# Norms of a two-layer hybrid block: sums of squares in columns, and three output tiles of the next projection per channel tile

## The chip, the cores and the metric

One core of a Trainium2 chip runs the whole forward pass in one launch. The metric is the device time of the launch in microseconds, lower being better. Engines: TensorE (PE; PEld are its weight loads), VectorE (DVE), ScalarE (ACT), GpSimd (POOL), and SyncE (SP), which issues most of the DMAs. TensorE has two clock levels, 1.2 and 2.4 GHz; a "granted clock" of 0.50 is the lower one and 1.00 the full one.

## The reference

Two layers over 256 latent tokens and a prefix of 256 context tokens, model width 1024, float32. What matters here is the norm that stands ahead of each projection: twice per layer, so four times in all.

```python
def rms_norm(x, g):
    xf = x.astype(jnp.float32)
    y = xf * lax.rsqrt(jnp.mean(xf * xf, axis=-1, keepdims=True) + RMS_EPS)
    return (y * g.astype(jnp.float32)).astype(x.dtype)

def modulate(h, shift, scale):
    return h * (1.0 + scale) + shift

for layer in range(DEPTH):
    ...
    hc = modulate(rms_norm(cs, p["g_norm1"]), mod_c[0], mod_c[1])
    hx = modulate(rms_norm(x, p["g_norm1"]), mod_x[0], mod_x[1])
    zr_c, zm_c, zf_c, zg_c = jnp.split(hc @ p["w_in"], IN_SPLITS, axis=-1)
    zr_x, zm_x, zf_x, zg_x = jnp.split(hx @ p["w_in"], IN_SPLITS, axis=-1)
    ...
    hx2 = modulate(rms_norm(x_mid, p["g_norm2"]), mod_x[3], mod_x[4])
    x_new = x_mid + mod_x[5] * swiglu(hx2, p["w_ffn_in"], p["w_ffn_out"])
    ...
```

## The kernel before

**Layout.** The token stream stays on the chip as `X`, [128 channels, 8 channel tiles (`DT`), 512 tokens (`TOK`)]: channels lie on partitions, tokens in columns, context first. In the last layer's second norm only the 256 latent tokens are left (`t0 = 256`, so `n = 256`).

**Precision.** Products of projections run in three passes: each float32 operand is cut into a high part of fewer bits and the rest, and `product3` (L366 to L370) adds high x high, high x low and low x high in PSUM. The high part of a weight tile is made by ScalarE (`make_high`, L329), the low part by VectorE from it (`make_low`, L332). Matmuls of plain float32 operands, such as those of the sums, leave two records each in the trace.

**Weights.** A load brings 1 MB into one of three slots of `RING`, by SyncE's DMA queue; a chunk is one output tile of 128 columns, eight channel tiles deep, and two chunks lie in a load. Cut chunks live in `W_high` and `W_low`, three deep (`CHUNKS = 3`). Chunk c needs the buffer of chunk c - 3, so its high part waits until the products of that one are done (`high`, `used`). `high_ahead` and `low_ahead` cut the first three chunks of the next stage's weights already in the norm; the next stage then skips these (`early`).

**Stages.** The kernel is a row of stages (`stage()`, a block with one program per engine); an engine begins a stage only once all have ended the last. The order is written by hand and kept by semaphores (`squares`, `sums`, `scaled`, `gate_ready`, `h_ready`, `evacuated` and others); `x.mark(instruction)` counts one up, `x.count(engine)` counts without an instruction.

**The norm stage** (`norm`, L567) has two halves. First half: ScalarE squares the eight channel tiles (L577); TensorE multiplies each by the all-ones matrix `ones`, which leaves the sum over channels on all 128 partitions (L591, bank 0, [128, n]); VectorE takes the mean (L608) and the reciprocal (L610); ScalarE the root (L580), whose table is loaded before. Meanwhile ScalarE makes the high parts of three chunks and VectorE their low parts. Second half, over 16 cells (8 channel tiles x 2 segments of 256 tokens; 8 cells where n is 256): VectorE multiplies by scale and inverse (L618), ScalarE adds the shift and rounds to the high part (L584), VectorE makes the low part three cells behind (L625); every third cell's low part is GpSimd's (L635, L637). As soon as both segments of channel tile k are there, TensorE adds its three products to output tile 0 of the next projection, in bank 0. In the first norm of a layer SyncE also saves both parts of H to DRAM (L646).

**The next stage** is `project_rwkv` (15 output tiles) or `ffn_in` (44). TensorE begins with output tile 1, whose weights are already cut, while ScalarE takes tile 0 out of PSUM and cuts chunk 3, and VectorE does its part of both. In `project_rwkv` VectorE's order is L693, L696 (neighbouring tokens mixed in), then the low part of chunk 3; in `ffn_in` the low part of chunk 3 comes first.

Of the kernel before, what the change touches and what calls it, by code (L numbers as in the profile page):

```python
# [179 lines left out]
def build_in(ctx, nc, ins, out):  # L180
# [383 lines left out]
        Signal.end_stage()  # L564


    def norm(scale, shift, t0, ahead, save=False):  # L567
        n = TOK - t0
        sq = carve(WORK, 0, DT, TOK)
        rms = carve(WORK, DT * TOK, TOK)  # L570
        segs = [s for s in range(2) if s * CTX >= t0]
        cells = [(k, s) for k in range(DT) for s in segs]
        with stage() as block:
            @block.scalar
            def _(act):
                for k in range(DT):
                    squares.mark(nc.scalar.activation(sq[:, k, t0:], X[:, k, t0:], ACT.Square))  # L577
                ahead.high_ahead(act)
                act.wait_ge(*dve_sig(2))
                inverse_rms.mark(nc.scalar.activation(rms[:, t0:], rms[:, t0:], ACT.Sqrt))  # L580
                for i, (k, s) in enumerate(cells):
                    a, b = s * CTX, (s + 1) * CTX
                    act.wait_ge(*scaled(i + 1))
                    gate_ready.mark(nc.scalar.activation(HS[0][:, k, a:b], sq[:, k, a:b], ACT.Identity, bias=shift[:, k, s:s + 1]))  # L584


            @block.tensor
            def _(pe):
                for k in range(DT):
                    pe.wait_ge(*squares(k + 1))  # L590
                    last = nc.tensor.matmul(BANK[:, 0, 0:n], ones[:], sq[:, k, t0:], start=(k == 0), stop=(k == DT - 1))  # L591
                sums.mark(last)

                w0 = ahead.part(0, 0), ahead.part(1, 0)
                pe.wait_ge(*low_ready(1))
                for k in range(DT):
                    i = len(segs) * (k + 1)
                    pe.wait_ge(*gate_ready(i))
                    pe.wait_ge(*h_ready(i - i // 3))
                    if i // 3:  # L600
                        pe.wait_ge(*evacuated(i // 3))
                    product3(BANK[:, 0, 0:n], [x[:, k] for x in w0], [x[:, k, t0:] for x in HS], k == 0, k == DT - 1)

            @block.vector
            def _(dve):
                ahead.low_ahead(dve)
                dve.wait_ge(*sums(1))
                dve_sig.mark(nc.vector.tensor_scalar(rms[:, t0:], BANK[:, 0, 0:n], 1.0 / D, RMS_EPS, ALU.mult, ALU.add))  # L608
                dve.wait_ge(*dve_sig(1))
                dve_sig.mark(nc.vector.reciprocal(rms[:, t0:], rms[:, t0:]))  # L610
                dve.wait_ge(*inverse_rms(1))
                LAG = 3
                lows = [i for i in range(len(cells)) if i % 3 != 2]
                for i in range(len(cells) + LAG):
                    if i < len(cells):
                        k, s = cells[i]
                        a, b = s * CTX, (s + 1) * CTX
                        scaled.mark(nc.vector.scalar_tensor_tensor(sq[:, k, a:b], X[:, k, a:b], scale[:, k, s:s + 1],  # L618
                                                                   rms[:, a:b], ALU.mult, ALU.mult))
                    if i >= LAG and i - LAG in lows:  # L620

                        k, s = cells[i - LAG]
                        a, b = s * CTX, (s + 1) * CTX
                        dve.wait_ge(*gate_ready(i - LAG + 1))
                        h_ready.mark(nc.vector.scalar_tensor_tensor(HS[1][:, k, a:b], sq[:, k, a:b], shift[:, k, s:s + 1],  # L625
                                                                    HS[0][:, k, a:b].bitcast(FP32), ALU.add, ALU.subtract))
# [30 lines left out]
    def project_rwkv(l, w):  # L657
        with stage() as block:
# [4 lines left out]

            @block.tensor
            def _(pe):
                product.count(pe)
                for m in range(1, Z_TILES):
                    wm = w.arrived(pe, m)
                    if m >= 4:
                        pe.wait_ge(*evacuated(m - 3))  # L670
                    for k in range(DT):
                        last = product3(BANK[:, m % 4], [x[:, k] for x in wm], [x[:, k] for x in HS], k == 0, k == DT - 1)
                    product.mark(last)
# [1232 lines left out]
    def ffn_in(l, t0, w, ahead):  # L1906
        n = TOK - t0
        tile = lambda u: FTMP[:, u % 2, 0:n]
        with stage() as block:  # L1909
# [3 lines left out]

            @block.tensor
            def _(pe):
                pe_sig.count(pe)
                for u in range(FT):
                    for g in range(2):
                        if u + g == 0:
                            continue  # L1920
                        wm = w.arrived(pe, 2 * u + g)
                        if u >= 2:
# [82 lines left out]
    for l in range(DEPTH):  # L2005
        t0 = CTX if l == DEPTH - 1 else 0
        w_rwkv = rwkv_weights(l)
        modulation(l, w_modulation, w_rwkv)
        norm(scale_1, mod[:, 0], 0, w_rwkv, save=True)
        project_rwkv(l, w_rwkv)  # L2010
        features()
        scan(l < DEPTH - 1)
# [7 lines left out]
        merge(l, t0, w_merge, w_out)  # L2020
        w_ffn_in, w_ffn_out = ffn_in_weights(l), ffn_out_weights(l)
        project_out(l, t0, w_out, w_ffn_in)
        norm(scale_2, mod[:, 3], t0, w_ffn_in)
        ffn_in(l, t0, w_ffn_in, w_ffn_out)
        w_modulation = modulation_weights(l + 1) if l + 1 < DEPTH else None
        ffn_out(l, t0, w_ffn_out, w_modulation)
# [40 lines left out]
```

## Time and profile before

| | us |
|---|---|
| median of 3 runs | 2599.65 |
| lowest and highest | 2588.39, 2602.11 |
| the profiled execution | 2587.97 |
| its span, first to last instruction | 2586.1 |
| mean granted clock of TensorE | 0.932 |

| engine | busy us | share of the span |
|---|---|---|
| TensorE, matmuls | 2244.5 | 87% |
| TensorE, weight loads | 1706.8 | 66% |
| VectorE | 1341.7 | 52% |
| ScalarE | 919.7 | 36% |
| GpSimd | 364.2 | 14% |

The four norms run at 103.1 to 133.6, 1092.2 to 1122.7, 1573.4 to 1603.9 and 2364.3 to 2383.5 us from the span's start. A share of busy time is a mean over stages with different limits, so what a norm costs is read in its own stretch. "Busy" for TensorE contains the latency of each matmul: a product of 512 columns is drawn 0.40 us long at the full clock, while products follow one another every 0.23.

### The profile page before, as it was taken

The page shows a single profiled execution, that of the slowest core. Times are in us where ns is not written, and L with a number is a line of the kernel's source. Part 1 is how long each engine was busy: PE and PEld are TensorE (multiplying, and loading weights), DVE is VectorE, ACT ScalarE, POOL GpSimd, SP SyncE. Part 2 cuts the span into 40 slices and gives each one's busy share as a digit, 9 for nine tenths or more (in the row PEclk, how much of TensorE's full clock was granted, in tenths as well). Part 3 has the DMA queues.
Part 4 walks back from the last instruction along what each step waited for, and adds up shares of the span by engine and source line. Part 5 has one row for each costly group of instructions (what it writes and reads, how often), then busy time and mean ns, then how long its engine had stood idle before and what let it go on. Part 6 is the DMA issues. An engine that isn't in the chain of part 4 may idle for free. (4 is left out here: it accounts for less than half of the span.)

```text
span 2586.1 us, 47543 instructions
## 1 busy us (share of the span) xinstructions
PE 2244.5 (87%) x19733; PEld 1706.8 (66%) x19733; DVE 1341.7 (52%) x2028; ACT 919.7 (36%) x1597; POOL 364.2 (14%) x461
## 2 busy tenths in 40 slices
PE   6896788879998999889999987958888798997998
PEld 2383677743256888668887834827777534997998
DVE  5747767762373333353332266487766535454544
ACT  4623444423042222232222165234433223343442
POOL 1102433300300001010000011033323021010000
PEclk9998999989699999899999988979999878998999
DMA  8630000020011333113232285100000301463543
GB/s 290 210 138 1 2 0 2 0 109 19 0 34 59 98 94 102 65 66 98 98 98 98 82 282 199 61 1 1 0 1 1 126 1 37 143 190 114 179 164 131
DMA packets 157292, 219.44 MB, mean 85 GB/s; under 512 B 6814, under 2 KB 123768, under 8 KB 156128
## 3 DMA queue, kind: packets, MB, share of 16 engines
q1 hardware_dynamic: 155648, 215.74, 25.0%
q8 instruction: 102, 1.67, 0.3%
q0 software_dynamic: 1504, 1.71, 0.2%
q14 instruction: 38, 0.31, 0.0%
HBM read 208.00 MB, written 9.44 MB: 84 GB/s over the span
## 5 line engine op out<-in xcount | busy, mean ns | idle before, releaser
L332 DVE TENSOR_TENSOR W_low<-RING,W_high 128x1024 fp32r<-128x1024 f32 x364 | 444.9, 1231 | 483.8 <-ACT W_high L329 483.0
L329 ACT ACTIVATE W_high<-RING 128x1024 fp32r<-128x1024 f32 x364 | 380.0, 1053 | 662.7 <-PE BANK L370 614.2
L368 PE MATMUL BANK<-H_high,W_high 128*128 128x512 f32 (+2 forms) x1472 | 526.9, 358 | 76.9 <-ACT H_high L584 35.5
L369 PE MATMUL BANK<-H_low,W_high 128*128 128x512 f32 (+2 forms) x1472 | 520.4, 354 | 0.0
L370 PE MATMUL BANK<-H_high,W_low 128*128 128x512 f32 (+2 forms) x1472 | 520.0, 353 | 0.0
L368 PEld LDWEIGHTS BANK<-H_high,W_high 128*128 128x128 f32 (+1 forms) x1472 | 283.5, 193 | 131.5 <-issue 51.5
L370 PEld LDWEIGHTS BANK<-H_high,W_low 128*128 128x128 f32 (+1 forms) x1472 | 283.7, 193 | 38.3
L369 PEld LDWEIGHTS BANK<-H_low,W_high 128*128 128x128 f32 (+1 forms) x1472 | 284.3, 193 | 36.8 <-issue 1.1
L1160 PE MATMUL BANK<-RING,WORK 64*64 64x64 f32 x4096 | 170.9, 224 | 48.5 <-DVE RING L1098 31.7
L1160 PEld LDWEIGHTS BANK<-RING,WORK 64*64 64x64 f32 x4096 | 149.1, 139 | 61.7 <-issue 61.5
L973 POOL TENSOR_TENSOR WORK<-WORK,masks 128x256 f32<-128x256 f32 x160 | 120.3, 763 | 155.4 <-PE BANK L1160 151.8
L368 PE MATMUL BANK<-hidden_high,W_high 128*128 128x512 f32 (+1 forms) x352 | 120.3, 342 | 12.0 <-PEq L1909 12.0
L1114 DVE TENSOR_TENSOR RING<-RING,BANK 128x512 f32<-128x512 f32 x128 | 85.6, 685 | 83.6 <-PE BANK L1160 83.0
L1160 PE MATMUL BANK<-RING 64*64 64x128 f32 (+1 forms) x1536 | 79.5, 263 | 53.7 <-DVE RING L1075 53.7
L370 PE MATMUL BANK<-hidden_high,W_low 128*128 128x512 f32 (+1 forms) x352 | 119.5, 340 | 0.0
L369 PE MATMUL BANK<-hidden_low,W_high 128*128 128x512 f32 (+1 forms) x352 | 118.9, 338 | 0.0
L1027 ACT ACTIVATE WORK<-BANK 128x256 f32<-128x256 f32 (+1 forms) x160 | 56.4, 362 | 172.6 <-PE BANK L1160 165.4
L1160 PEld LDWEIGHTS BANK<-RING 64*64 64x64 f32 x1536 | 75.1, 140 | 56.6 <-issue 55.7
L1160 PE MATMUL BANK<-WORK,RING 64*64 64x64 f32 x2560 | 109.0, 226 | 3.7 <-issue 1.0
L1847 POOL TENSOR_TENSOR merge_tiles<-merge_tiles 128x512 f32<-128x512 f32 (+1 forms) x32 | 33.8, 1065 | 476.9 <-DVE merge_tiles L1829 476.9
L1160 PEld LDWEIGHTS BANK<-WORK,RING 64*64 64x64 f32 x2560 | 94.8, 140 | 8.0 <-issue 6.7
L368 PE MATMUL BANK<-W_high,silu_c_high 128*2 128x512 f32 x192 | 78.0, 406 | 19.0 <-DVE W_low L332 13.7
(268 smaller groups left out, 3454.4 us busy)
## 6 DMA issues: line engine op xcount, KB each, us to landing
RING<-w_mod_dram SPq DMA_DIRECT2D x48, 1024.0 KB, 5.1
RING<-w_in_dram SPq DMA_DIRECT2D x46, 1024.0 KB, 5.3
RING<-w_ffn_in_dram SPq DMA_DIRECT2D x44, 1024.0 KB, 5.0
RING<-w_ffn_out_dram SPq DMA_DIRECT2D x22, 1024.0 KB, 4.8
RING<-w_out_dram SPq DMA_DIRECT2D x8, 1024.0 KB, 5.1
h_high<-H_high SPq DMA_DIRECT2D x2, 2048.0 KB, 6.4
h_low<-H_low SPq DMA_DIRECT2D x2, 2048.0 KB, 11.9
H_high<-h_high SPq DMA_DIRECT2D x2, 2048.0 KB, 10.8
```

Source lines behind the costliest of these rows:

```text
L329: high_ready.mark(nc.scalar.activation(self.part(0, c), self.raw(c), ACT.Copy))
L332: low_ready.mark(nc.vector.tensor_tensor(self.part(1, c), self.raw(c), self.part(0, c).bitcast(FP32), ALU.subtract))
L368: nc.tensor.matmul(out, w[0], x[0], start=start, stop=False)
L369: nc.tensor.matmul(out, w[0], x[1], start=False, stop=False)
L370: return nc.tensor.matmul(out, w[1], x[0], start=False, stop=stop)
L973: s_lm[d].mark(nc.gpsimd.tensor_tensor(LM[d], LTS[d], lanes(level_mask(d, l)), ALU.mult))
L1027: s_x1_out[d].mark(nc.scalar.activation(X1[d][:, :, cols], pairs(4 * d + B_L, 0)[:, :, cols], ACT.Copy))
L1114: s_t[d].mark(nc.vector.tensor_tensor(T2[d].rearrange("p q j t -> p (q j t)"), T2[d].rearrange("p q j t -> p (q j t)"), BANK[:, 4 * d + B_ ...
L1160: last = nc.tensor.matmul(BANK[rows, bank, at + j * width:at + (j + 1) * width], lhs(j)[rows], rhs(j)[rows], start=True, stop=True)
L1847: pool_sig.mark(nc.gpsimd.tensor_tensor(total(m), total(m), gate(u), ALU.add))
```

## The change

In `norm`: ScalarE makes the three high parts ahead of its squares, and squares only four of the eight channel tiles; VectorE squares the other four with a multiplication. TensorE's sums swap the operands: a tile of 128 tokens of squares is the stationary operand and one column of `ones` the moving one, so that the sum of each token comes out as one value on the token's own partition, [128, 4] for 512 tokens. Mean, reciprocal and root work on this small array; a root of one column ahead of the wait loads the table. TensorE then spreads the inverse back over all partitions, as [128, n] in bank 4, with the inverse as a stationary operand of step zero and the identity as the moving one, and VectorE's cells read it there. The products of the second half go to three output tiles, in three banks, rather than to one. VectorE makes the third low part only after the reciprocal. In `project_rwkv` and `ffn_in` TensorE counts three tiles as done at the start and begins with the fourth.

```diff
-    def norm(scale, shift, t0, ahead, save=False):
+    def norm(scale, shift, t0, ahead, banks, save=False):
...
-        rms = carve(WORK, DT * TOK, TOK)
+        inverse = carve(WORK, DT * TOK, 4)
+        table = carve(WORK, DT * TOK + 4, 1)
...
+        tiles = range(t0 // P, 4)
+        SUMS, RMS = 3, 4
+        ACT_SQUARES = DT // 2
         with stage() as block:
             @block.scalar
             def _(act):
-                for k in range(DT):
+                ahead.high_ahead(act)
+                for k in range(ACT_SQUARES):
                     squares.mark(nc.scalar.activation(sq[:, k, t0:], X[:, k, t0:], ACT.Square))
-                ahead.high_ahead(act)
+
+                nc.scalar.activation(table, ones[:, 0:1], ACT.Sqrt)
                 act.wait_ge(*dve_sig(2))
-                inverse_rms.mark(nc.scalar.activation(rms[:, t0:], rms[:, t0:], ACT.Sqrt))
+                inverse_rms.mark(nc.scalar.activation(inverse[:, tiles.start:], inverse[:, tiles.start:], ACT.Sqrt))
...
             @block.tensor
             def _(pe):
-                for k in range(DT):
-                    pe.wait_ge(*squares(k + 1))
-                    last = nc.tensor.matmul(BANK[:, 0, 0:n], ones[:], sq[:, k, t0:], start=(k == 0), stop=(k == DT - 1))
+                done = [0, 0]
+                for i in range(DT):
+                    k = i // 2 + i % 2 * ACT_SQUARES
+                    done[i % 2] += 1
+                    pe.wait_ge(*(first_cut if i % 2 else squares)(done[i % 2]))
+                    for t in tiles:
+                        last = nc.tensor.matmul(BANK[:, SUMS, t:t + 1], sq[:, k, t * P:(t + 1) * P], ones[:, 0:1],
+                                                start=(i == 0 and t == tiles.start), stop=(i == DT - 1 and t == 3))
                 sums.mark(last)
-
-                w0 = ahead.part(0, 0), ahead.part(1, 0)
-                pe.wait_ge(*low_ready(1))
+                pe.wait_ge(*inverse_rms(1))
+                for t in tiles:
+                    last = nc.tensor.matmul(BANK[:, RMS, t * P:(t + 1) * P], inverse[:, t:t + 1].to_broadcast([P, P]), ident[:], start=True, stop=True)
+                merged.mark(last)
+
+                weights = [(ahead.part(0, c), ahead.part(1, c)) for c in range(CHUNKS)]
+                pe.wait_ge(*low_ready(CHUNKS))
...
-                    product3(BANK[:, 0, 0:n], [x[:, k] for x in w0], [x[:, k, t0:] for x in HS], k == 0, k == DT - 1)
+                    for w, bank in zip(weights, banks):
+                        product3(BANK[:, bank, 0:n], [x[:, k] for x in w], [x[:, k, t0:] for x in HS], k == 0, k == DT - 1)
...
             @block.vector
             def _(dve):
-                ahead.low_ahead(dve)
-                dve.wait_ge(*sums(1))
-                dve_sig.mark(nc.vector.tensor_scalar(rms[:, t0:], BANK[:, 0, 0:n], 1.0 / D, RMS_EPS, ALU.mult, ALU.add))
-                dve.wait_ge(*dve_sig(1))
-                dve_sig.mark(nc.vector.reciprocal(rms[:, t0:], rms[:, t0:]))
-                dve.wait_ge(*inverse_rms(1))
+                for k in range(ACT_SQUARES, DT):
+                    first_cut.mark(nc.vector.tensor_tensor(sq[:, k, t0:], X[:, k, t0:], X[:, k, t0:], ALU.mult))
+                for c in range(CHUNKS):
+                    if c == CHUNKS - 1:
+                        dve.wait_ge(*sums(1))
+                        dve_sig.mark(nc.vector.tensor_scalar(inverse[:, tiles.start:], BANK[:, SUMS, tiles.start:4], 1.0 / D, RMS_EPS, ALU.mult, ALU.add))
+                        dve.wait_ge(*dve_sig(1))
+                        dve_sig.mark(nc.vector.reciprocal(inverse[:, tiles.start:], inverse[:, tiles.start:]))
+                    dve.wait_ge(*high_ready(c + 1))
+                    ahead.make_low(c)
+                dve.wait_ge(*merged(1))
...
-                                                                   rms[:, a:b], ALU.mult, ALU.mult))
+                                                                   BANK[:, RMS, a:b], ALU.mult, ALU.mult))
...
-                product.count(pe)
-                for m in range(1, Z_TILES):
+                for m in range(CHUNKS):
+                    product.count(pe)
+                for m in range(CHUNKS, Z_TILES):
...
-                pe_sig.count(pe)
+                for c in range(CHUNKS):
+                    (product if c % 2 else pe_sig).count(pe)
...
-                        if u + g == 0:
+                        if 2 * u + g < CHUNKS:
                             continue
...
-        norm(scale_1, mod[:, 0], 0, w_rwkv, save=True)
+        norm(scale_1, mod[:, 0], 0, w_rwkv, (0, 1, 2), save=True)
...
-        norm(scale_2, mod[:, 3], t0, w_ffn_in)
+        norm(scale_2, mod[:, 3], t0, w_ffn_in, (0, 2, 1))
```

## Rows read from the trace of the kernel before

**Rows 1.** Windows by stage: length, busy us (instructions) of each engine, granted clock, DMA.

```profile
103.00:117.40 14.40, 8.82 (x16) 3.61 (x16) 7.54 (x5) 9.00 (x13) 0.00 (x0) 0.88 0.04 15
117.40:133.50 16.10, 10.03 (x24) 5.70 (x24) 13.58 (x27) 7.61 (x17) 9.52 (x10) 0.68 0.04 16
133.50:215.00 81.50, 76.42 (x336) 63.00 (x336) 38.43 (x43) 23.62 (x29) 2.36 (x4) 0.99 0.31 107
...
1092.20:1106.50 14.30, 8.83 (x16) 3.55 (x16) 7.54 (x5) 8.99 (x13) 0.00 (x0) 0.79 0.00 1
...
2373.80:2383.40 9.60, 6.64 (x24) 5.49 (x24) 6.96 (x14) 3.79 (x9) 3.75 (x4) 0.50 0.00 0
2383.40:2510.00 126.60, 124.27 (x1032) 124.09 (x1032) 67.39 (x86) 59.10 (x88) 0.00 (x0) 1.00 0.55 184
```

**Rows 2.** Timeline, first norm: start us, duration us, engine, line, operation, count, idle before.

```profile
102.17 0.17 DVE L561 TENSOR_SCALAR scale<-mod 128x16 f32<-128x16 f32 x1
...
103.13 4.26 ACT L577 ACTIVATE WORK<-X 128x512 f32<-128x512 f32 x8 [1.75 <-PEq L482]
103.82 8.82 PE L591 MATMUL BANK<-WORK,ones 128*128 128x512 f32 x16 [1.98 <-ACT WORK L577]
...
107.31 2.93 ACT L329 ACTIVATE W_high<-RING 128x1024 fp32r<-128x1024 f32 x3
...
112.68 0.69 DVE L608 TENSOR_SCALAR WORK<-BANK 128x512 f32<-128x512 f32 x1 [0.80 <-PE BANK L591]
113.40 3.35 DVE L610 RECIPROCAL WORK<-WORK 128x512 f32<-128x512 f32 x1
116.79 0.63 ACT L580 ACTIVATE WORK<-WORK 128x512 f32<-128x512 f32 x1 [5.25 <-DVE WORK L610]
117.45 1.67 DVE L618 SCALAR_TENSOR_TENSOR WORK<-X,scale,WORK 128x256 f32<-128x256 f32 x4 [0.70 <-ACT WORK L580]
```

**Rows 3.** One window of 1 us in the same stretch.

```profile
104.00:105.00 1.00, 1.00 (x2) 0.48 (x3) 0.00 (x0) 1.00 (x3) 0.00 (x0) 0.50 0.02 8
```

**Rows 4.** Groups by shape, weight loads: busy us, mean ns, idle before.

```profile
L370 PEld LDWEIGHTS BANK<-W_high,silu_c_low 128*2 128x2 f32 x192 | 16.4, 86 | 29.9 <-issue 12.3
...
L1704 PEld LDWEIGHTS BANK<-WORK 128*128 128x128 f32 x96 | 18.3, 190 | 2.5
```

**Rows 5.** Timeline: small transposes, a stream of 64-column loads, 256-column products.

```profile
100.69 0.32 PEld L520 LDWEIGHTS BANK<-ident,WORK 2*128 2x128 f32 x4 [0.46 <-issue]
...
401.12 1.94 PEld L1259 LDWEIGHTS BANK<-WORK 128*64 128x64 f32 x32
...
2381.79 0.41 PE L369 MATMUL BANK<-H_low,W_high 128*128 128x256 f32 x1
2382.00 0.41 PE L370 MATMUL BANK<-H_high,W_low 128*128 128x256 f32 x1
```

**Rows 6.** Timeline, first norm's products, and the next stage's start.

```profile
120.59 0.77 PE L368 MATMUL BANK<-H_high,W_high 128*128 128x512 f32 x1 [7.95 <-ACT H_high L584]
...
132.72 0.40 PE L370 MATMUL BANK<-H_high,W_low 128*128 128x512 f32 x1
...
133.59 0.47 PE L368 MATMUL BANK<-H_high,W_high 128*128 128x512 f32 x1 [0.48 <-PEq L573]
```

**Rows 7.** Timeline, cutting the fourth weight tile, after norms 1 and 2.

```profile
135.74 1.22 DVE L332 TENSOR_TENSOR W_low<-RING,W_high 128x1024 fp32r<-128x1024 f32 x1
...
1122.69 1.06 ACT L329 ACTIVATE W_high<-RING 128x1024 fp32r<-128x1024 f32 x1 [3.33 <-PEq L160]
...
1123.78 1.23 DVE L332 TENSOR_TENSOR W_low<-RING,W_high 128x1024 fp32r<-128x1024 f32 x1 [3.64 <-ACT W_high L329]
```

**Rows 8.** Timeline, the fourth norm (256 tokens).

```profile
2364.25 2.56 ACT L577 ACTIVATE WORK<-X 128x256 f32<-128x256 f32 x8 [8.20 <-PEq L1865]
...
2373.89 1.67 DVE L618 SCALAR_TENSOR_TENSOR WORK<-X,scale,WORK 128x256 f32<-128x256 f32 x4 [0.48 <-ACT WORK L580]
...
2376.10 0.55 PE L368 MATMUL BANK<-H_high,W_high 128*128 128x256 f32 x1 [7.66 <-ACT H_high L584]
```

## The prediction

> **What bounds the kernel now.** I read the windows by stage first [rows 1]. In the projections TensorE is never free: 336 matmuls are 76.4 us of the 81.5 after the first norm, 1032 are 124.3 of 126.6 after the fourth, at the full clock. The four norms are the holes between them. Each has two halves. In the first (14.4 us at 512 tokens) TensorE has 16 records, and VectorE and ScalarE take turns; in the second (16.1 us) TensorE has 24 products of 0.23 us (5.5 us at the full clock) and VectorE is busy 13.6 us: it makes the cells, and it is the bound. The second and the third norm repeat the first to 0.02 us, so one is read and counted three times; the fourth has 256 tokens. Everything after a norm waits for it, so a microsecond there is one of the span.
>
> The timeline of the first half [rows 2] reads as a chain: eight squares on ScalarE from 103.13 (0.53 apart); TensorE 0.69 behind them until 112.64; then 0.69 for the mean, 3.35 for the reciprocal of 512 columns, 0.63 for the root; the first cell at 117.45. I call that moment S; it is 14.32 after the stage's start, and 9.64 after it in the fourth norm [rows 8]. From S, the first product starts 3.14 later [rows 6], the last at 132.72, and the next stage's first matmul at 133.59 (S + 16.14).
>
> **The change, part by part. First half.**
>
> ScalarE's order. The three high halves of the weights, 2.93 us [rows 2], now stand ahead of the squares, and TensorE's first group waits for ScalarE's first square. In the kernel before they lay beside TensorE's work and cost nothing. What queues behind that wait is all of the sums. So TensorE starts at 103.13 + 2.93 + 0.69 = 106.75 instead of 103.82. VectorE's four squares (nearest row: 0.69 for 512 columns, L608) are done by then, and its first two low halves after them, 1.2 us each, fit before the sums. Halving the squares thus buys nothing: both engines end before TensorE does.
>
> The sums. Eight matmuls of 512 columns by `ones` (16 records; each float32 matmul leaves two) become 32 matmuls with a 128-column stationary tile of squares and one moving column: 64 records, each with a load of its own. The trace has no such record. A load of two columns takes 86 ns, one of 128 float32 columns 190 [rows 4], so the columns themselves cost 104 ns. The stream of 64-column loads runs at 1.94 / 32 = 0.061 us each, which doubled is 0.12 [rows 5]; and the 1032 records after the fourth norm, with 128-column loads, run at 0.120 each at the full clock [rows 1]. At the lower clock such records stand 0.213 apart [rows 5], 2381.79 to 2382.00. From below there is only the transposes' row: four loads in 0.32, at most 0.08 each [rows 5]. I take the loads as the price, since the row of 190 ns is of this very shape and type.
>
> The Trainium skill, page "TensorE: Matmul & The Clock Gate", section "LDWEIGHTS (loading the stationary operand)", speaks against this edit: a load costs its columns divided by 1.2 GHz, however little is then streamed. The rows agree at the full clock (104 ns against its 107). By its figure alone the 64 loads would be an estimated 6.8 us, and the first half about 1 us shorter than before, not longer.
>
> Which clock? TensorE is idle from 101.8 in both kernels; in the trace the clock was down to 0.50 in 104 to 105 [rows 3], two microseconds after that. Now the idle time lasts until 106.75, so the sums start at the lower level. Before, about four 512-column records went by until it rose (16 x 0.43 + 0.3 would be 7.1; the group took 8.82, and each slow record adds 0.43). But those streamed columns all the time. The new ones stream a single column between loads, and in the fourth norm even products that made TensorE 6.64 us busy out of 9.6 left the clock at 0.50 [rows 1]. I take the lower level for the whole of the sums: 64 x 0.213 = 13.6, against 8.8 before.
>
> From the sums to the cells. On [128, 4] the mean and the reciprocal cost 0.21 each with their hop (0.17 for 16 columns [rows 2]) and the root 0.25 instead of 4.67 in all: this is the true gain. Added are the last record's latency, 0.3 (0.77 for a product whose slow pitch is 0.43 [rows 6]), and four matmuls that spread the result: 8 records, 1.7 + 0.3 at the lower clock. The dummy root only fixes where the table is loaded. VectorE's third low half, 1.2 us, lies beside this.
>
> Sum of the first half: 2.93 + 0.69 + 13.63 + 0.3 + 0.42 + 0.25 + 2.0 = 20.2 after the start, against 14.32: **+5.9**, three times, 17.7. Fourth norm: two token tiles, 32 + 4 records: 2.93 + 0.5 + 6.82 + 0.3 + 0.42 + 0.25 + 1.15 = 12.4 against 9.64: **+2.7**. Together +20.4.
>
> **Second half.** Reading the inverse from PSUM instead of SBUF may change the 0.47 us of a cell a little; it costs nothing as TensorE is now last. It has 72 products instead of 24: 72 x 0.2275 (76.42 / 336 [rows 1]) = 16.4, plus 2.0 for a slow start (3.5 us in the trace, where the group's window had a mean clock of 0.68). Then the stage change, 0.64 from the end of 132.72's product to 133.59 [rows 6]. Removed from the next stage: two tiles of 24 products, 10.9. But those two tiles were the cover for cutting the fourth weight tile: ScalarE and VectorE begin it at the stage's start, and VectorE delivers it at 136.96, 3.4 after the start, or 2.3 after the start of the FFN stage [rows 7]. TensorE now stands idle for it, some 4 us with the stage change, and may come back slow: 0 to 1.75, I take 0.9.
>
> From S to tile 3, before: 16.1 + 10.9 = 27.0. After: 3.14 + 16.4 + 2.0 + 0.64 + 3.4 + 0.9 = 26.5 (-0.5) ahead of the RWKV projection, twice; 25.4 (-1.6) ahead of the FFN. Fourth norm: before 9.6 + 48 x 0.12 + 0.2 = 15.6; after 2.2 [rows 8] + 72 x 0.12 + 2.2 (its clock stayed low throughout) + 0.64 + 2.3 + 0.7 = 16.7 (+1.1). Together -1.5. So the three tiles per channel, which look like the large gain, only refill a hole that then opens 3 us later in the next stage.
>
> The DMA queues: the saves of H and the next loads leave at the same points of their stages; the fourth load is wanted a tile later than it lands in both. No change.
>
> **Total: +20.4 - 1.5 = +19.** The profiled execution took 2587.97 us (span 2586.1), 11.7 below the median of the three runs, 2599.65. On the median the forecast is 2618; on the profiled level 2607.
>
> **The rivals.**
>
> A, the forecast: lower clock and full loads during the sums. +19, between +12 (records at 0.19, later stages starting at the full clock) and +25 (0.23, slow restarts everywhere).
>
> B, the clock rises during the sums as it did before. Then 18 records at 0.213 and 46 at 0.12 make 9.4, the spreading loses 0.75, and a norm's first half is +0.8 (fourth +0.8): total +2, between -6 and +9. It ends on the other side of my forecast: no change. Its place is TensorE between 106.75 and 120, its price is 4.3 us a norm, and it decides where the clock rises before half of the 64 records are through. For it: the loads keep TensorE busy. Against it: almost nothing streams. The same skill page (section "What's actually happening") says only that the clock follows how busy TensorE has been, not whether a stream of loads counts.
>
> C, faster: the loads cost what those of the small transposes do (0.08, mostly the full clock). Sums 5.1, spreading 1.2: the first half is 10.9, -3.4 each and -1.9; total -14, and -21 if the products too then start at the full clock. Against it stands the 190 ns row.
>
> D, the change doesn't do what it says: the third tile is not fed in time, or the stage's idle is not there. Since cells come every 1.7 us or so and nine products need 2.05, TensorE is the slower; I give this nothing of its own, its effect is inside the ranges.
>
> **How the numbers follow.** A 0.53, B 0.35, C 0.12. The low run of before, 2588.39, shows that the level itself may lie 11 lower; the range runs from B on that level, 2590, to A's upper half on the median, 2629, and leaves out C and the ends. A measurement of this kernel can tell about 0.5% (13 us) from no change. Slower by more than that: nine tenths of A, 0.47. Within: the rest of A, most of B, a fifth of C: 0.41. Faster: 0.12.
>
> **What would show it.** Right: 64 records of L591's successor 0.21 apart at a clock of 0.50; VectorE's first cell 20 us after the stage's start; TensorE without gaps from S + 3.1 for 18 us; then an idle time of 3 to 4 us that ends with the low half L332. Wrong: a clock of 1.00 in the sums, or records below 0.1 apart (C); a next stage that starts without that idle time.

## The result, and the profile after

The changed kernel took 2625.1 us (median of four runs, 2621.69 to 2626.26); the kernel before took 2596.31 (median of four runs, 2588.39 to 2602.11). The ratio is 1.0119, with a 95% interval from 1.0097 to 1.014: the change costs 28.8 us. The profiled execution took 2621.69 us, 33.7 more than that of before; its span is 2619.9.

The sums, the cells and the start of the next stage, in the first norm. This is the timeline of the changed kernel (start us, duration us, engine, line, operation, count; in brackets the idle time before it and what ended it):

```profile
103.58 2.95 ACT L329 ACTIVATE W_high<-RING 128x1024 fp32r<-128x1024 f32 x3 [1.75 <-PEq L482]
103.61 2.50 DVE L622 TENSOR_TENSOR WORK<-X 128x512 f32<-128x512 f32 x4 [0.31 <-PEq L482]
...
106.44 2.17 ACT L582 ACTIVATE WORK<-X 128x512 f32<-128x512 f32 x4
107.11 13.73 PEld L600 LDWEIGHTS BANK<-ones,WORK 128*128 128x128 f32 x64 [4.90 <-ACT WORK L582]
107.11 13.81 PE L600 MATMUL BANK<-ones,WORK 128*128 128x1 f32 x64 [4.82 <-ACT WORK L582]
...
120.96 0.16 DVE L626 TENSOR_SCALAR WORK<-BANK 128x4 f32<-128x4 f32 x1 [12.59 <-PE BANK L600]
...
121.62 2.07 PE L605 MATMUL BANK<-ident,WORK 128*128 128x128 f32 x8 [0.70 <-ACT WORK L586]
123.73 1.66 DVE L638 SCALAR_TENSOR_TENSOR WORK<-X,scale,BANK 128x256 f32<-128x256 f32 x4 [1.29 <-PE BANK L605]
...
126.72 0.76 PE L368 MATMUL BANK<-H_high,W_high 128*128 128x512 f32 x1 [3.02 <-ACT H_high L590]
...
131.97 0.40 PE L368 MATMUL BANK<-H_high,W_high 128*128 128x512 f32 x1
...
145.41 0.39 PE L370 MATMUL BANK<-H_high,W_low 128*128 128x512 f32 x1
149.67 0.80 PE L368 MATMUL BANK<-H_high,W_high 128*128 128x512 f32 x1 [3.87 <-DVE W_low L332]
```

Windows of the same stretch (length us, then busy us and instructions of PE, PEld, DVE, ACT and POOL, the granted clock, DMA share, GB/s):

```profile
103.00:105.00 2.00, 0.00 (x0) 0.00 (x0) 1.66 (x6) 1.42 (x2) 0.00 (x0) 0.91 0.58 206
105.00:109.00 4.00, 1.89 (x9) 1.89 (x10) 3.37 (x4) 3.98 (x7) 0.00 (x0) 0.50 0.00 0
109.00:120.00 11.00, 11.00 (x53) 11.00 (x53) 0.00 (x0) 1.12 (x2) 0.00 (x0) 0.50 0.00 0
120.00:127.00 7.00, 3.27 (x14) 2.92 (x14) 4.72 (x12) 2.42 (x7) 1.25 (x2) 0.50 0.00 0
127.00:132.00 5.00, 5.00 (x13) 3.84 (x13) 5.00 (x14) 3.75 (x8) 4.22 (x6) 0.50 0.02 3
132.00:146.00 14.00, 13.80 (x61) 11.05 (x59) 2.59 (x7) 1.42 (x3) 3.22 (x4) 1.00 0.71 300
146.00:150.00 4.00, 0.33 (x1) 0.33 (x2) 3.02 (x4) 3.77 (x6) 0.00 (x0) 0.88 0.68 206
150.00:156.00 6.00, 6.00 (x15) 4.65 (x15) 4.69 (x6) 0.90 (x1) 0.00 (x0) 0.51 0.69 216
```

Read them against [rows 1, 2, 6]. The sums, 8.82 us before, now take 13.81, 64 records 0.213 apart, and begin 3.5 us after the stage's start instead of 0.7, behind ScalarE's three high halves. In 109 to 120 TensorE and its weight load are busy all the time, yet the clock is 0.50, the lower of its two levels (1.2 GHz), until twelve products of 512 columns have gone by at 131.97. The small tail that was to be gained is there (0.16 for the mean, 0.18 for the reciprocal, 0.21 for the root, all on four columns), but the first cell comes 20.15 us after the stage's start instead of 14.32. At the other end stands the hole, 3.87 us until the low half of the fourth tile is there, and behind it a second slow stretch until 155.9.

Measured in the two traces (us). The first half is counted from ScalarE's first instruction to the first cell. "Together" is the change of the time from the norm's border to the border behind the next stage; a border is where all engines have come to the stage's end, 0.07 us before ScalarE's first instruction.

| norm | first half, before → after | second half and next stage, change | together |
|---|---|---|---|
| 1 | 14.32 → 20.15 | +1.9 | +7.7 |
| 2 | 14.33 → 20.16 | 0.0 | +5.8 |
| 3 | 14.32 → 20.16 | +0.7 | +6.5 |
| 4 | 9.64 → 12.24 | +2.2 | +4.8 |

That is 24.8 of the 33.7 us between the two profiled executions. The rest is elsewhere: 7.5 in the first of the two scans (280.8 to 288.4), -3.9 in the second modulation, 1.6 in the stage behind each of the two scans, the others 2.0 or less. (The expectation of the run "before again", below, counts 25.2 and 8.5 where these borders give 24.8 and 8.9.)

### The profile page after: what moved, and what is told of

It is laid out like the page before. It is cut to its first block and busy times, and to the rows that moved or that the text cites. A ratio compares the mean times of both kernels' runs of the same rounds, so it can differ in the third digit from the quotient of the medians.

```text
span 2619.9 us, 47931 instructions
## 1 busy us (share of the span) xinstructions
PE 2290.6 (87%) x19921; PEld 1768.8 (68%) x19921; DVE 1327.6 (51%) x2044; ACT 909.6 (35%) x1585; POOL 360.7 (14%) x461
## 5 line engine op out<-in xcount | busy, mean ns | idle before, releaser
L1181 PE MATMUL BANK<-RING,WORK 64*64 64x64 f32 x4096 | 173.5, 226 | 42.4 <-DVE RING L1119 28.8
## 6 DMA issues: line engine op xcount, KB each, us to landing
h_low<-H_low SPq DMA_DIRECT2D x2, 2048.0 KB, 10.9
```

The lines of the kernel that those rows point to most:

```text
L1181: last = nc.tensor.matmul(BANK[rows, bank, at + j * width:at + (j + 1) * width], lhs(j)[rows], rhs(j)[rows], start=True, stop=True)
```

## The experiments

Times are compared with the kernel before on the same chip. "Norm and next stage" stands for the last column of the table above, norm by norm, between the one profiled execution of each kernel and the first profiled one of the kernel before. It leaves out what other stages gain or lose, so it need not equal the change of the time.

**Half of the change each.** The first kernel keeps the norm of before and adds only the three tiles; the second has two tiles instead of three; the third has the column sums and one tile.

```diff
# e1: norm of before
-                w0 = ahead.part(0, 0), ahead.part(1, 0)
-                pe.wait_ge(*low_ready(1))
+                weights = [(ahead.part(0, c), ahead.part(1, c)) for c in range(len(banks))]
+                pe.wait_ge(*low_ready(len(banks)))
...
-                    product3(BANK[:, 0, 0:n], [x[:, k] for x in w0], [x[:, k, t0:] for x in HS], k == 0, k == DT - 1)
+                    for w, bank in zip(weights, banks):
+                        product3(BANK[:, bank, 0:n], [x[:, k] for x in w], [x[:, k, t0:] for x in HS], k == 0, k == DT - 1)
# e2: the same, with banks
+        norm(scale_1, mod[:, 0], 0, w_rwkv, (0, 1), save=True)
+        norm(scale_2, mod[:, 3], t0, w_ffn_in, (0, 2))
# e3: the changed kernel, with banks
+        norm(scale_1, mod[:, 0], 0, w_rwkv, (0,), save=True)
+        norm(scale_2, mod[:, 3], t0, w_ffn_in, (0,))
```

> The kernel before with the second half of the change alone: three output tiles per channel tile, the sums and the small operations as before. My account: the first cell still comes 14.3 us after the stage's start; TensorE then has 72 products without gaps, and the next stage opens a hole of about 4 us (2.9 before the FFN) that ends with the low half of the fourth weight tile, after which the clock is low for some microseconds. Norm and projection together -1 to +2 us per norm, 0 to +7 in all (time within 0.3% of before). Rival 1, the three tiles are what costs the changed kernel its 29 us: +20 us or more. Rival 2, they gain and the sums ate more than 29: -10 us or more.

Measured: 2596.57 us (ten runs) against 2591.82 (fifteen), +4.8, ratio 1.0023 [1.0008, 1.0038]. Norm and next stage: +0.9, -0.4, +3.3, +1.9, together +5.7. The three tiles bring nothing, even with the old sums.

> The kernel before with two output tiles per channel tile instead of one, all else as before. My account: 48 products (10.9 us at the full clock) fit beside the 13.6 us of the cells, and the third tile (5.5 us) still covers the 3.4 us in which the fourth weight tile is cut. No hole in the next stage, so each 512-token norm gains nearly a whole tile: -5 us each, -2.5 in the fourth, -18 us in all (ratio 0.993). Rival, any further tile in the norm only moves TensorE's idle time: within 4 us of before.

Measured: 2573.93 us (six runs), -17.9, ratio 0.9935 [0.9916, 0.9954]. Norm and next stage: -4.5, -4.3, -4.6, -1.9, together -15.4. The timelines of TensorE at the start of the next stage show why; first that of the three tiles, then that of the two:

```profile
142.90 0.80 PE L368 MATMUL BANK<-H_high,W_high 128*128 128x512 f32 x1 [3.87 <-DVE W_low L332]
```

```profile
135.12 0.47 PE L368 MATMUL BANK<-H_high,W_high 128*128 128x512 f32 x1 [0.60 <-PEq L573]
```

With two tiles the next stage begins with the third, which lies ready, and its 24 products are the cover under which the fourth is cut. With three, TensorE waits 3.87 us and comes back at the lower clock, for 5.5 us after the first norm and 6.1 after the third. The third tile moves 24 products (5.5 us) from behind the border to ahead of it, where they make the stage longer: beside VectorE's 13.6 us of cells there is room for 48 products (11 us at the full clock), not for 72 (16.4). With three tiles the first norm's stage is 5.8 us longer than before (+0.8 with two tiles), and its next stage 4.9 shorter (5.3 with two): the third tile costs 5 us, and the next stage gives back nothing for it.

> The changed kernel with one output tile per channel tile: the first half of the change alone. My account: the first cell comes 20.2 us after the stage's start (12.3 in the fourth norm), 5.8 and 2.6 us later than before, and the rest is as before: +20 us (ratio 1.008). Rival, the sums in columns cost nothing by themselves and the three tiles do the harm: within 5 us of before.

Measured: 2609.38 us (four runs), +17.6, ratio 1.0077 [1.0048, 1.0107]. The first cell comes 20.16 us after the start (12.24 in the fourth norm), as expected, and the time is near the expected +20. But norm and next stage give only +3.1, +3.3, +3.1, +1.4, together +10.9; much of the rest lies in the first scan, 7.4 us longer than in the first profile of before. With one tile the second half should have been that of before; it was 2.7 us shorter, since the sixteen cells took less time. That miss led to the run on the inverse's place, below.

**What holds the clock down.** The changed kernel with the squares ahead of the high halves, as before: the sums then start as early as they did in the kernel before.

```diff
# e4
-                ahead.high_ahead(act)
                 for k in range(ACT_SQUARES):
                     squares.mark(nc.scalar.activation(sq[:, k, t0:], X[:, k, t0:], ACT.Square))
+                ahead.high_ahead(act)
```

> The changed kernel with ScalarE's four squares ahead of the three high halves, as in the kernel before. My account: the order is worth its 2.9 us, since TensorE's first group waits for ScalarE's first square: the first cell comes 17.3 us after the start, -2.9 per norm against the changed kernel, about -12 us in all, and still 3 us later than before per norm. Rival, the second operand (VectorE's squares, or the high halves themselves) is late instead: the first cell at 19 to 20 us.

Measured: 2605.42 us (one run), 13.6 above before. The first cell comes 16.95, 16.14, 16.40 and 7.31 us after the start, 3.2, 4.0, 3.8 and 4.9 earlier than with the change: the 2.9 of the order, and some records at the full clock. Norm and next stage +5.8 against before, 19.0 less than with the change. Two stretches of its windows and the weight loads of the fourth norm:

```profile
104.00:105.00 1.00, 0.83 (x6) 0.83 (x6) 1.00 (x3) 1.00 (x3) 0.00 (x0) 0.80 0.05 16
105.00:106.00 1.00, 1.00 (x7) 1.00 (x6) 1.00 (x2) 1.00 (x3) 0.00 (x0) 0.50 0.00 0
106.00:117.00 11.00, 11.00 (x53) 11.00 (x54) 2.37 (x3) 4.00 (x5) 0.00 (x0) 0.50 0.00 0
2381.91:2383.40 1.49, 1.02 (x9) 1.02 (x10) 1.43 (x4) 1.49 (x5) 0.00 (x0) 1.00 0.00 0
2383.40:2384.90 1.50, 1.50 (x15) 1.50 (x14) 0.68 (x1) 1.50 (x2) 0.00 (x0) 0.94 0.00 0
2384.90:2387.00 2.10, 2.10 (x12) 2.10 (x11) 1.68 (x2) 2.08 (x3) 0.00 (x0) 0.50 0.00 0
```

```profile
2382.38 4.80 PEld L599 LDWEIGHTS BANK<-ones,WORK 128*128 128x128 f32 x32 [1.49 <-ACT WORK L581]
```

Here the sums begin at the full clock, and the clock falls in the midst of them, in the fourth norm after TensorE has done nothing but load for 2.3 us, at 0.12 us a record (the 1.49 us of idle time ahead of them may have a share in that). In the first norm it falls 0.4 us into the stream and does not come back in the 13.4 us that it takes. In the kernel before, sums of 512 columns that started at the same place saw the clock rise within their 8.8 us [rows 2, 3]. So this stream of loads neither held the clock nor raised it. The next run asks it the other way round: the same 64 loads, 128 moving columns instead of one.

```diff
# e5: 128 equal columns of sums, of which one is read
-  matmul(BANK[:, SUMS, t:t + 1], sq[:, k, t * P:(t + 1) * P], ones[:, 0:1],
+  matmul(BANK[:, SUMS, t * P:(t + 1) * P], sq[:, k, t * P:(t + 1) * P], ones[:],
-  dve ... BANK[:, SUMS, tiles.start:4]
+  dve ... BANK[:, SUMS].rearrange("p (t n) -> p t n", n=P)[:, tiles.start:, 0]
```

> The changed kernel with 128 moving columns of ones instead of one in the sums: the same 64 records and loads, 128 times the streaming, the same values. My account (the loads set the distance of the records at either clock, and streaming decides whether the clock rises): the clock comes back within the sums, about 18 records at 0.213 and 46 at 0.12, so the sums take 9 to 10 us instead of 13.5 and the first cell comes 15 to 16 us after the start instead of 20.1; about -4.5 us per norm against the changed kernel. Rival 1, the clock does not depend on what streams, only on TensorE having work: no change, 13.5 us. Rival 2, streaming adds to the loads: longer than 13.5 us.

Measured: 2602.51 us (one run), 8.1 above before; the first cell comes 14.60, 15.33, 14.99 and 9.92 us after the start; norm and next stage +3.4 against before, 21.4 less than with the change. The sums and their windows:

```profile
108.92 8.98 PEld L600 LDWEIGHTS BANK<-ones,WORK 128*128 128x128 f32 x64 [4.91 <-ACT WORK L582]
108.92 9.17 PE L600 MATMUL BANK<-ones,WORK 128*128 128x128 f32 x64 [4.82 <-ACT WORK L582]
```

```profile
108.92:112.60 3.68, 3.68 (x17) 3.68 (x18) 1.27 (x2) 2.99 (x5) 0.00 (x0) 0.50 0.00 0
112.60:118.00 5.40, 5.40 (x49) 5.30 (x48) 0.00 (x0) 0.00 (x0) 0.00 (x0) 0.99 0.00 0
```

128 times the streamed columns, and the sums end 4.6 us earlier. Seventeen records go by at 0.21; then the clock rises, and the other 47 stand 0.12 apart. In the other three norms it rises 5.3, 4.6 and 2.8 us into the sums. In both kernels the distance of the records is that of the loads, as the prediction had it; what the single column cost was the clock.

**The inverse in PSUM.** The kernel before, with one edit: the root is written to a bank, and the cells read it there.

```diff
# e6
+        RMS = 4
-                inverse_rms.mark(nc.scalar.activation(rms[:, t0:], rms[:, t0:], ACT.Sqrt))
+                inverse_rms.mark(nc.scalar.activation(BANK[:, RMS, t0:], rms[:, t0:], ACT.Sqrt))
...
-                                                                   rms[:, a:b], ALU.mult, ALU.mult))
+                                                                   BANK[:, RMS, a:b], ALU.mult, ALU.mult))
```

> The kernel before, with the root written to PSUM and read there by the cells; nothing else. In the changed kernel VectorE's cells took 0.48 us throughout, where before many took 0.6 to 0.96 beside GpSimd. My account: with one operand in PSUM VectorE and GpSimd no longer hold each other up, the second half is 2.7 us shorter per 512-token norm (13.6 us of VectorE become 10.9) and 1 to 1.3 in the fourth, -9 us in all (ratio 0.9965). Rival, the shorter cells come from something else in the change (TensorE's place, ScalarE's order): no change here.

Measured: 2580.57 us (seven runs) against 2594.41 (ten), -13.8, ratio 0.9951 [0.9936, 0.9967]; the norms are shorter by 2.9, 2.8, 2.9 and 1.35, together 9.9, and the next stages the same within 0.2. The cells on VectorE and GpSimd, first of the kernel before, then of this one:

```profile
119.44 0.48 DVE L618 SCALAR_TENSOR_TENSOR WORK<-X,scale,WORK 128x256 f32<-128x256 f32 x1
119.83 0.61 DVE L625 SCALAR_TENSOR_TENSOR H_low<-WORK,mod,H_high 128x256 fp32r<-128x256 f32 x1
120.37 1.36 DVE L618 SCALAR_TENSOR_TENSOR WORK<-X,scale,WORK 128x256 f32<-128x256 f32 x2
...
119.38 1.25 POOL L635 TENSOR_SCALAR WORK<-WORK,mod 128x256 f32<-128x256 f32 x1 [86.53 <-ACT H_high L584]
```

```profile
118.87 1.65 DVE L619 SCALAR_TENSOR_TENSOR WORK<-X,scale,BANK 128x256 f32<-128x256 f32 x4 [0.67 <-ACT BANK L581]
...
121.23 0.48 DVE L626 SCALAR_TENSOR_TENSOR H_low<-WORK,mod,H_high 128x256 fp32r<-128x256 f32 x1
121.63 0.86 DVE L619 SCALAR_TENSOR_TENSOR WORK<-X,scale,BANK 128x256 f32<-128x256 f32 x2
...
120.79 0.93 POOL L636 TENSOR_SCALAR WORK<-WORK,mod 128x256 f32<-128x256 f32 x1 [87.66 <-ACT H_high L585]
```

Two cells beside GpSimd's work took 1.36 and now take 0.86; GpSimd's own went from 1.25 to 0.93. The first four cells, before GpSimd has begun, take 1.67 [rows 2] and 1.65. So it is not that PSUM is quicker to read: two operands in SBUF made the two engines hold each other up. The Trainium skill, page "SBUF — State Buffer", section "SBUF: two separate sides", says this: VectorE and GpSimd share a pair of ports under an exclusive lock, and an operation of VectorE with two inputs in SBUF takes it against a GpSimd operation that reads SBUF. The trace agrees in the main, with 0.5 us for two cells, but not in every record. In this run the low parts still read two tiles of SBUF; those that follow a cell take 0.48 beside GpSimd's `TENSOR_SCALAR`, which takes 0.93. Only at a norm's end, where low parts follow one another directly, does one take 0.62 and GpSimd 1.26. Which engine waits, and for how long, these runs do not settle.

**Putting it together.** Two versions with two tiles, the inverse in PSUM and the squares ahead of the high halves; VectorE makes the third low part after the cells. In the first, the sums are eight one-pass matmuls, over squares rounded to fp32r (so this part is computed less exactly than in the reference), half of them made by VectorE; the mean is folded into the squares. In the second, reciprocal and root are also replaced by exp(-0.5 ln(mean + eps)) on ScalarE, which makes the third high part after the cells.

```diff
# e7, on top of e2 and e6
-                for k in range(DT):
-                    squares.mark(nc.scalar.activation(sq[:, k, t0:], X[:, k, t0:], ACT.Square))
+                for k in range(0, DT, 2):
+                    squares.mark(nc.scalar.activation(SQ_R[:, k, t0:], X[:, k, t0:], ACT.Square, scale=D ** -0.5))
...
+                for k in range(1, DT, 2):
+                    first_cut.mark(nc.vector.scalar_tensor_tensor(SQ_R[:, k, t0:], X[:, k, t0:], 1.0 / D, X[:, k, t0:], ALU.mult, ALU.mult))
...
-                    last = nc.tensor.matmul(BANK[:, 0, 0:n], ones[:], sq[:, k, t0:], ...)
+                    last = nc.tensor.matmul(BANK[:, SUMS, 0:n], ONES_R, SQ_R[:, k, t0:], ...)
# e8, on top of e7
-                dve_sig.mark(nc.vector.tensor_scalar(rms[:, t0:], BANK[:, SUMS, 0:n], RMS_EPS, None, ALU.add))
-                dve_sig.mark(nc.vector.reciprocal(rms[:, t0:], rms[:, t0:]))
-                inverse_rms.mark(nc.scalar.activation(BANK[:, RMS, t0:], rms[:, t0:], ACT.Sqrt))
+                act_sig.mark(nc.scalar.activation(rms[:, t0:], BANK[:, SUMS, 0:n], ACT.Ln, bias=eps[:]))
+                inverse_rms.mark(nc.scalar.activation(BANK[:, RMS, t0:], rms[:, t0:], ACT.Exp, scale=-0.5))
```

> The kernel before with what the runs so far speak for: two output tiles, the inverse in PSUM, squares shared by ScalarE and VectorE and scaled by 1/1024, and the sums as one pass (squares rounded to float32r, 8 records of 512 columns instead of 16). The third low half is cut after the cells. My account: sums end 4.5 us after the start, first cell at 9.8 instead of 14.3; the cells take 10.9 us instead of 13.6, but TensorE's 48 products (10.9 us and 2 of slow clock) now set the end; per 512-token norm -4.5 and -5.4, in the fourth -3 and -2.5: -35 us in all (ratio 0.986). Rival, the low clock at the start of the products eats it: -20 us.

Measured: 2556.37 us (four runs), -38.0, ratio 0.9861 [0.9836, 0.9886]. First cell 9.52, 9.38, 9.38 and 6.66 us after the start; norm and next stage together -33.3.

> The same with the inverse root made by ScalarE as exp(-0.5 ln(mean + eps)), reading and writing PSUM, in the place of VectorE's add and reciprocal and ScalarE's root; the third high half after the cells. My account: two operations of 0.63 us and at most two table loads of 1.28 instead of 4.7 us: first cell at 7 to 8 us, -2.5 us per norm against the run before it, -45 us in all (ratio 0.983). Rival, the table loads fall between the sums and the cells and the third high half is late for the next stage: no gain on it.

Measured: 2551.41 us (four runs), -43.0, ratio 0.9839 [0.9814, 0.9864], the lowest time here, though its interval overlaps that of the version before it. Its first half:

```profile
103.67 3.06 PEld L602 LDWEIGHTS BANK<-squares_r,ones_r 128*128 128x128 f32 x8 [2.13 <-POOL ones_r L645]
103.70 3.52 PE L602 MATMUL BANK<-squares_r,ones_r 128*128 128x512 f32 x8 [2.07 <-ACT squares_r L583]
...
107.03 1.28 ACT L587 ACT_TABLE_LOAD   x1
108.33 0.69 ACT L587 ACTIVATE WORK<-BANK,eps 128x512 f32<-128x512 f32 x1
109.03 1.28 ACT L589 ACT_TABLE_LOAD   x1
110.33 0.60 ACT L589 ACTIVATE BANK<-WORK 128x512 f32<-128x512 f32 x1
110.96 1.66 DVE L631 SCALAR_TENSOR_TENSOR WORK<-X,scale,BANK 128x256 f32<-128x256 f32 x4 [2.50 <-ACT BANK L589]
```

The first cell comes at 8.03. The time is near the -45 expected, but norm and next stage gave -37.9, only 4.6 less than the version before. Of the two table loads of 1.28 one lies between Ln and Exp and the other ends 1.1 us after the sums. And the products, which start 1.3 to 1.5 us earlier, start at the lower clock, for 3.1, 4.6 and 6.1 us after the three first halves (5.3, 6.2 and 3.4 with the reciprocal). In the third norm that took back nearly all of the earlier start (25.32 us for the stage against 25.41 with the reciprocal).

**The level, and the rest of the loss.** The kernel before twice more, and the changed one once, to see what a stage far from the norms does by itself.

> The kernel before, unchanged, profiled again. The two profiles differ by 33.7 us, of which the four norms and the stages behind them hold 25.2; 8.5 lie in stages whose code is the same, 7.5 of them in the first scan (280.7 us before, 288.2 after). My account: that is the scan's own spread, which a second profile of the same kernel shows too: its norms to 0.1 us, its first scan anywhere in 280 to 289. Rival, 280.7 belongs to this kernel and the change costs the scan 7.5 us: 280.7 again, within 0.5.

> The same kernel a third time, for the same reason: if the first scan stands at a value of its own again, the spread is the scan's.

> The changed kernel, unchanged, profiled again: norms and the stages behind them as in the first profile to 1 us or so (20.1 us to the first cell), the first scan again in 280 to 289 by my account, 288.2 within 0.5 by the rival.

Measured: 2593.66, 2595.12 and 2624.97 us; the kernel before alongside 2593.87. The norms of before repeat within 0.1 us, but for the third in "a third time", which took 31.6 instead of 30.2. In the changed kernel again, norm and next stage came to +23.8. The first scan does not, neither in length nor in clock. Its windows, whole scan, in this order: before, before again, before a third time, after, after again:

```profile
259.64:540.36 280.72, 226.50 (x5761) 208.47 (x5761) 192.81 (x355) 111.14 (x289) 96.82 (x129) 0.97 0.00 1
```

```profile
261.98:546.58 284.60, 232.02 (x5760) 214.14 (x5761) 193.78 (x355) 111.12 (x289) 96.06 (x129) 0.95 0.00 1
```

```profile
263.12:545.03 281.91, 228.74 (x5761) 210.98 (x5761) 193.03 (x355) 111.12 (x289) 96.81 (x129) 0.96 0.00 1
```

```profile
267.54:555.77 288.23, 236.09 (x5760) 218.21 (x5761) 193.42 (x354) 111.12 (x289) 95.71 (x129) 0.93 0.00 1
```

```profile
266.52:555.67 289.15, 233.06 (x5760) 215.17 (x5761) 193.10 (x354) 111.33 (x289) 97.00 (x129) 0.94 0.00 1
```

The same instructions in all five; VectorE, ScalarE and GpSimd are busy for the same time within 1.3 us, TensorE for up to 10 us more, at a mean clock of 0.93 to 0.94 instead of 0.95 to 0.97. So the 6.3 us that the first scan adds (mean of the last two over the mean of the first three) go with slow stretches of the clock inside it, and 3.9 us of spread lie in the kernel before alone. The rival, 280.7 again, is out. But the account put on record, one spread from 280 to 289 for both kernels, did not come either: before gave 280.7 to 284.6 and the changed kernel 288.2 and 289.2, with no overlap in these five. The three other kernels with the column sums had it too (288.1 to 288.3, at a clock of 0.93 to 0.95), three with the old sums 283.2 to 284.4, the last two versions 287.2 and 282.8. The clock is not all of it: with the columns and one tile TensorE was busy in the scan for 231.77 us at 0.95, in "before again" for 232.02 at 0.95, and yet the scan took 288.12 against 284.60. Nor is a shift of the start all of it: these two scans begin at 262.20 and 261.98. The cause stays open.

## Why the prediction was right, and where it was not

The forecast was 2618, +19 on 2599.65; measured were 2625.1 and +28.8, inside the range. The likeliest case, lower clock and full loads in the sums, is the one that came true, and the mechanism of the first half is shown by the runs above. That the time came within 7 us is in part luck: the change itself was 10 us too small. By steps:

- **The first half** was forecast at +20.4 and measured at +20.1 (5.8, 5.8, 5.8, 2.6). Its terms hold too: the start of the sums, 106.75 forecast for a stage that begins at 103.13, or 3.6 after the start, measured 3.5; 64 x 0.213 = 13.6, measured 13.8; the spreading 2.0, measured 2.1. Of the two prices at hand for a load, 0.08 and 0.19, the upper one was right. Rival C fell with it, and rival B with the clock of 0.50. B was not far-fetched: with 128 moving columns it happens, and the clock rises after seventeen records in the first norm (18 were forecast for B).
- **"Reading the inverse from PSUM ... costs nothing as TensorE is now last"** failed as a step, though not in this sum. I took it for a matter of 0.47 us a cell; I had not seen that VectorE's operations beside GpSimd's took longer than that: in the first norm two pairs of cells 1.36 instead of 0.86, and six of the low parts 0.61 to 0.96 instead of 0.48, 2.6 us in all. It is worth 9.9 us in a kernel where VectorE's cells set the end (e6), and it is why norm and next stage lost 10.9 with the columns alone, and not the 20.1 of their first halves. In the changed kernel TensorE is indeed last, so that the gain lies idle.
- **The second half** was forecast at -1.5 and measured at +4.7 (1.9, 0.0, 0.7, 2.2). The hole came where and as long as it was forecast: 3.4 us from ScalarE's first instruction of the stage to TensorE's first product, in forecast and measurement. The term that was mis-sized is the return after the hole, "0 to 1.75, I take 0.9" (0.7 in the fourth norm). It cost 3.0, 1.7, 2.6 and 1.6 us, 8.9 in all where 3.4 were forecast: after the first norm fifteen records took 6.41 us and not 3.41. The slow start of the products, put at 2.0, cost 2.5 after the first norm (twelve records 0.43 apart), 3.0 after the second, where it lasted 6.2 us, and 1.8 after the third. In the fourth norm the 2.2 for products at the lower clock was right: some 25 of the 72 ran 0.213 apart. These costs are not fixed. In the second profile of the changed kernel, after the same idle time of 3.87 us, TensorE ran slowly for 3.1 us after the first norm and 3.2 after the third, where it was 6.2 and 5.4 in the first profile.
- **The hidden assumption** that stages away from the norms stay as they are was worth another 8.9 us between the two profiled executions, mostly in the first scan; no term of the sum stood for it, and its cause is open.
- **The level.** I set the forecast on 2599.65; with a fourth run the median of before became 2596.31, so that 3 us of the error of the change do not show in the time.

The two halves of the change do not add: three tiles alone +5.7, columns alone +10.9, both +24.8 (norm and next stage). The columns alone are softened by the 2.7 us a norm that the cells gain beside GpSimd; with three tiles TensorE is last and this is lost. Without that gain the columns are worth the 20.1 of their first halves, and 20.1 + 5.7 = 25.8 stands against the 24.8 measured; that last step is worked out, not run.

## What to carry to other kernels

Before work is moved ahead of a stage's border, look for what it covered behind it: two tiles here still left a cover for cutting the next and gained 15 us, three gained nothing. With one moving column or with 128, the price of these sums on TensorE was the number of weight loads; with one moving column the clock stayed low through the sums and the first products behind them. The versions that kept the data as the moving operand, in one pass of rounded squares, were the fastest here. Where VectorE and GpSimd worked side by side on SBUF, moving a shared operand to PSUM gained 9.9 us in the norms by one edit.

## What the runs showed of the chip

- A stream of 64 weight loads of 128 float32 columns with one moving column each keeps TensorE's records busy without a gap and leaves the granted clock at 0.50 for its whole 13.8 us. Started at the full clock, as in e4, it saw the clock fall. With 128 moving columns the clock rose 2.8 to 5.3 us into it, in each of the four norms of one run. The Trainium skill, page "TensorE: Matmul & The Clock Gate", section "What's actually happening", says that the clock comes up once TensorE has kept busy. By the records it was busy without a gap here, and the clock did not come up; the measurement decides.
- At the lower clock such a record, load and all, takes 0.213 us, at the full clock 0.12.
- An idle time of 3.87 us in TensorE was followed by 512-column products at the lower clock for 6.2 and 5.4 us in one execution of the changed kernel (3.0 and 2.6 us lost) and for 3.1 and 3.2 us in another.
- `SCALAR_TENSOR_TENSOR` of 128 x 256 with its inputs in SBUF takes 0.48 us on VectorE alone and up to 0.97 beside GpSimd; with one input in PSUM it took 0.48 beside GpSimd too.
- A reciprocal of 512 columns takes 3.35 us on VectorE; Ln and Exp of as many take 0.69 and 0.60 on ScalarE, but each brings a table load of 1.28.
